# One layer-stack kernel: sliding-window attention outputs laid out by features, gates before the pooling map, norm factor rows by transposes

### What is the reference?

```python
def rmsnorm(x, g):
    xf = x.astype(jnp.float32)
    y = xf * lax.rsqrt(jnp.mean(xf * xf, axis=-1, keepdims=True) + EPS)
    return (y * g.astype(jnp.float32)).astype(x.dtype)

def swa_mixer(q, k, v, sinks):      # 8 query heads, 2 key heads of 64, window 128, blocks of 128
    ...
    s = jnp.where(valid[None, :, None, None], s, -jnp.inf)
    m = jnp.maximum(jnp.max(s, axis=-1, keepdims=True), sink)
    p = jnp.exp(s - m)
    denom = jnp.sum(p, axis=-1, keepdims=True) + jnp.exp(sink - m)
    o = jnp.einsum('bnhgqk,bnkhd->bnqhgd', p / denom, vw)
    return o.reshape(B, T, SWA_Q_DIM).astype(q.dtype)

def pool_mixer(u, w_group, scale):  # four groups of 128 features, trailing windows of 2, 4, 8, 16
    ...
    d = pooled - uf.reshape(B, T, POOL_GROUPS, POOL_GROUP_DIM)
    y = jnp.einsum('btgc,gcd->btgd', d, w_group.astype(f32)).reshape(B, T, POOL_DIM)
    return (y * scale.astype(f32)).astype(u.dtype)

def second_block(...):
        h = rmsnorm_2(x, norm_mix_pre[l])
        proj = h @ w_in[l]
        ...
        y_a = gla_mixer(...) @ w_branch_gla[l]
        y_b = swa_mixer(...) @ w_branch_swa[l]
        y_c = pool_mixer(p_u, pool_w[l], pool_scale[l]) @ w_branch_pool[l]
        gate = jax.nn.sigmoid(gates.reshape(B, T, N_BRANCHES, D_MODEL))
        merged = gate[:, :, 0] * y_a + gate[:, :, 1] * y_b + gate[:, :, 2] * y_c
        x = x + rmsnorm_2(merged @ w_out[l], norm_mix_post[l])
        h = rmsnorm_2(x, norm_ffn_pre[l])
        f = conv_ffn(h, ffn_w_up[l], ffn_conv_w[l], ffn_conv_b[l], ffn_w_down[l])
        x = x + rmsnorm_2(f, norm_ffn_post[l])
```

### What was edited?

In each sliding step the attention's output is now made two steps later, for that step's four score blocks alone, with features on the partitions: the values are the stationary operand and the turned probabilities the moving one. The reciprocals of the denominators are spread as rows by products with the identity, copied by ScalarE, and multiplied in by VectorE. The outputs by tokens and the sixteen transposes at the end go. The turned probabilities are kept for two steps instead of four. The first two gate units of the last merge go before the pooling map; from there each branch follows the gate two ahead of it. The norm's factor rows are made by transposes of the broadcast column instead of products with the identity; the refinement works in a PSUM bank, into which ScalarE writes a second copy of its guess. In the last feed-forward, the sum over features goes after the seventh of eight chunks of the first four units instead of after the eighth.

```diff
@@ -190,6 +191,9 @@
 
 
 MERGE = [("gate", 0)] + [(part, c + (part == "gate")) for c in range(DC) for part in ("gate", "branch") if c + (part == "gate") < DC]
+
+LAST_MERGE = [part for c in range(DC) for part in ([("gate", c + 2)] if c + 2 < DC else []) + [("branch", c)]]
+LAST_TAKEN = [part for c in range(DC) for part in [("branch", c)] + ([("gate", c + 2)] if c + 2 < DC else [])]
 
 UNITS = {
...
@@ -207,7 +211,9 @@
     "swa": fm("w_swa", 6),
     "pool": fm("w_pool", 4),
     "pool_map": [("four", "w_group", 0)],
-    **{f"merge{b}": [("out", f"w_{part}", 3 * c + b) for part, c in MERGE] for b in range(3)},
+    **{f"merge{b}": [("out", f"w_{part}", 3 * c + b) for part, c in MERGE] for b in range(2)},
+    "merge2_first": [("out", "w_gate", 3 * c + 2) for c in range(2)],
+    "merge2": [("out", f"w_{part}", 3 * c + 2) for part, c in LAST_MERGE],
     "block_out": fm("w_block_out", 8),
     "convffn": ffn_units("w_up2", "w_down2"),
...
@@ -244,9 +250,9 @@
             order += [("turned", n - 1, e) for e in range(2)]
         if n == 2:
             order += [("gla_y", head) for head in range(GLA_HEADS)]
-        if n in (5, 9):
-            order += [("out", n // 4 * 2 - 2 + s) for s in range(2)]
-    return order + [("y", c) for c in range(4)]
+        if n >= 2:
+            order.append(("out", n - 2))
+    return order
 
 
...
@@ -477,16 +483,16 @@
         log_p = near[:, 2:4, :]
 
         merged_sum, at = region(A, DC, T)
-        sprobT, _ = region(at, 4, 2, T)
         branch1, at = halves_of("branch1", at, 4)
         branch0, at = halves_of("branch0", at, 4)
         sprob, at = region(at, 2, 2, T)
-        osb, at = region(at, NT, T)
+        sprobT, at = region(at, 2, 2, T)
         pd, at = halves_of("pd", at - 8 * T, 4)
         branch2, _ = halves_of("branch2", at, 4)
         branch = [branch0, branch1, branch2]
         merged, _ = halves_of("merged", at - 16 * T, DC)
         g_low = tmp[0:16, 3, :]
+        share_rows = tmp[:, 2, :].rearrange("p (a b) -> p a b", a=2)
         w_gate_up = sb("w_gate_up", [16, 256])
         level_mask = sb("level_mask", [P, LEVELS - 1, P])
         tot16 = sb("tot16", [P, 2, NT])
...
@@ -875,8 +893,7 @@
                 else:
                     work.wait_free(pe, m + 1)
                 for t in range(NT):
-                    mm = nc.tensor.matmul(work.bank(m + 1)[:, t * P:(t + 1) * P], rs_col[:, t:t + 1].to_broadcast([P, P]), ident[:],
-                                          start=True, stop=True)
+                    mm = nc.tensor.transpose(work.bank(m + 1)[:, t * P:(t + 1) * P], rs_col[:, t:t + 1].to_broadcast([P, P]), ident[:])
                 mm.then_inc(work.full[(m + 1) % BANKS], 1)
 
...
@@ -1003,8 +1020,9 @@
             def ffn(stage, norm_stage, ahead):
 
                 u, g, _ = base[stage]
-                together(u, g, ahead, hn_in, hn_wait(norm_stage))
-                norm_sum(norm_stage)
+                together(u, g, ahead, hn_in, hn_wait(norm_stage), after={DC - 2: lambda: norm_sum(norm_stage)} if ahead == 4 else {})
+                if ahead < 4:
+                    norm_sum(norm_stage)
                 features(u + ahead, g + ahead, max(3 - ahead, 0))
                 factor_row(norm_stage)
...
@@ -1431,11 +1446,31 @@
                         if b == 0:
                             work.wait_done(pe, SW["gla_y", k])
                         elif b == 1:
-                            work.wait_done(pe, SW["y", k])
+                            work.wait_done(pe, SW["out", 4 + k])
                         else:
                             pe.wait_ge(branch_ready, POOL_ORDER.index(k) + 1)
                     mm = product(stream.bank(g)[:], weight(u, k * P), lambda p: branch[b][:, p, k, :], k == 0, k == 3)
                 mm.then_inc(stream.full[g % BANKS], 1)
+
+            def step_out(n):
+
+                two = n // 4
+                m = SW["out", n]
+                work.wait_free(pe, m)
+                pe.wait_ge(shares_ready, n + 1)
+                for s in range(2):
+                    for e in range(2):
+                        at = 4 * n + 2 * e + s
+                        nc.tensor.matmul(work.bank(m)[64 * e:64 * e + 64, s * P:(s + 1) * P], rden[:, at:at + 1].to_broadcast([P, 64]), ident[:],
+                                         start=True, stop=True)
+                for e in range(2):
+                    work.wait_done(pe, SW["turned", n, e])
+                keys = [(2 * two, P, 2 * P, 0), (2 * two + 1, 3 * P, P, P)] + ([(2 * two - 1, 0, P, 0)] if two else [])
+                for j, (key, lo, w, to) in enumerate(keys):
+                    for e in range(2):
+                        mm = nc.tensor.matmul(work.bank(m)[64 * e:64 * e + 64, 256 + to:256 + to + w], sv[:, key, 64 * e:64 * e + 64],
+                                              sprobT[:, n % 2, e, lo:lo + w], start=(j == 0), stop=(j == len(keys) - 1))
+                mm.then_inc(work.full[m % BANKS], 1)
 
             def swa():
                 g = base["swa"][1]
@@ -1487,30 +1522,9 @@
                             for t in range(NT):
                                 mm = nc.tensor.transpose(work.bank(m)[:, t * P:(t + 1) * P], go[:, t, head * P:(head + 1) * P], ident[:])
                             mm.then_inc(work.full[m % BANKS], 1)
-                    if n in (5, 9):
-                        for c in range(4):
-                            for e in range(2):
-                                work.wait_done(pe, SW["turned", n - 5 + c, e])
-                        for s in range(2):
-                            i = n // 4 * 2 - 2 + s
-                            m = SW["out", i]
-                            work.wait_free(pe, m)
-                            for c in range(4):
-                                for e in range(2):
-                                    for b in range(0 if i else 1, 2):
-                                        mm = nc.tensor.matmul(work.bank(m)[:, c * P + 64 * e:c * P + 64 * e + 64],
-                                                              sprobT[:, c, e, 256 * s + b * P:256 * s + b * P + P],
-                                                              sv[:, i - 1 + b, 64 * e:64 * e + 64], start=(b == 0 or i == 0), stop=(b == 1))
-                            mm.then_inc(work.full[m % BANKS], 1)
+                    if 2 <= n < SWA_STEPS + 2:
+                        step_out(n - 2)
                     put_beside(*second)
-                    if n == 10:
-                        pe.wait_ge(osb_ready, NT)
-                        for c in range(4):
-                            m = SW["y", c]
-                            work.wait_free(pe, m)
-                            for i in range(NT):
-                                mm = nc.tensor.transpose(work.bank(m)[:, i * P:(i + 1) * P], osb[:, i, c * P:(c + 1) * P], ident[:])
-                            mm.then_inc(work.full[m % BANKS], 1)
 
             def put_beside(part, c, i):
 
...
@@ -1559,6 +1573,8 @@
             gla()
             swa()
             merge(1)
+            for c in range(2):
+                merge_gate(2, c)
             pool_map()
             merge(2)
             block_out()
...
@@ -1573,12 +1589,14 @@
             steps = Steps(scalar, act_steps)
             calls = [0]
 
-            def rsqrt_guess(n):
+            def rsqrt_guess(n, stage=None):
 
                 calls[0] += 1
                 scalar.wait_ge(ms_ready, calls[0])
                 steps.did(nc.scalar.activation(ln_ms[:, 0:n], ms[:, 0:n], ACT.Ln))
                 steps.settle()
+                if stage:
+                    nc.scalar.activation(work.bank(base[stage][2] + 1)[:, 0:n], ln_ms[:, 0:n], ACT.Exp, scale=-0.5)
                 nc.scalar.activation(rs0[:, 0:n], ln_ms[:, 0:n], ACT.Exp, scale=-0.5).then_inc(rs_guessed, 1)
 
             def square(stage, c, src):
...
@@ -1979,17 +1997,22 @@
                         if part == "gate":
                             merge_gate(0, c)
                     if 1 <= n <= SWA_STEPS:
-                        two, c = divmod(n - 1, 4)
                         for e in range(2):
                             m = SW["turned", n - 1, e]
                             work.wait_full(scalar, m)
-                            if two:
-                                work.wait_full(scalar, SW["out", 1])
-                            nc.scalar.activation(sprobT[:, c, e, :], work.bank(m)[:], ACT.Copy).then_inc(work.done[m % BANKS], 1)
+                            if n >= 3:
+                                work.wait_full(scalar, SW["out", n - 3])
+                            nc.scalar.activation(sprobT[:, (n - 1) % 2, e, :], work.bank(m)[:], ACT.Copy).then_inc(work.done[m % BANKS], 1)
+                    if 2 <= n < SWA_STEPS + 2:
+                        m = SW["out", n - 2]
+                        work.wait_full(scalar, m)
+                        if n >= 4:
+                            work.wait_done(scalar, SW["out", n - 4])
```

(110 more changed lines are left out.)

### What does the profiler show before the change?

How to read it: one execution, slowest core, us unless ns; L and a number is a source line. 1 busy time by engine, 2 the same in 40 slices (tenths; PEclk the granted TensorE clock), 3 DMA queues, 4 the chain that set the end, 5 groups by cost and what they waited for, 6 DMA issues and landing times.

```text
span 2136.6 us, 25270 instructions
## 1 busy us (share of the span) xinstructions
PE 2070.0 (97%) x9743; PEld 1692.3 (79%) x9743; DVE 793.7 (37%) x1229; ACT 494.4 (23%) x948; POOL 1506.2 (70%) x807
## 2 busy tenths in 40 slices
PE   8999999999999999999999999999998988999997
PEld 6888888888877677888888877777887767888886
DVE  4342222211434564222211144854265245555201
ACT  6122111111333543111111232233111142222101
POOL 7787777787866426777777877543586756777775
PEclk9999999999999999999999999999999989999998
DMA  4232333333322102332333322111222312222232
GB/s 163 89 99 89 98 98 98 102 95 100 92 80 72 49 31 71 102 98 93 95 110 92 104 89 79 62 58 50 81 88 88 101 52 89 98 98 98 92 100 74
DMA packets 67553, 187.85 MB, mean 88 GB/s; under 512 B 6904, under 2 KB 20496, under 8 KB 67472
## 3 DMA queue, kind: packets, MB, share of 16 engines
q1 hardware_dynamic: 66272, 184.08, 26.9%
q10 hardware_dynamic: 1200, 2.63, 0.4%
HBM read 184.59 MB, written 2.10 MB: 87 GB/s over the span
## 4 chain that ended last, share of the span: by engine, by line
PE 91%; DVE 4%; ACT 2%; POOL 1%; DMA 1%; issue 0%; ACTq 0%; POOLq 0%; DVEq 0%
PE stream_bank L884 28%; PE stream_bank L885 28%; PE stream_bank L886 28%; PE stream_bank L1158 1%; PE work_bank L1501 1%; PE work_bank L878 1%; PE work_bank L1353 1%; PE work_bank L1460 0%; POOL s_ring_low L766 0%; PE work_bank L1395 0%; DVE s_hn L2096 0%; PE work_bank L866 0%; ACT s_arena L1793 0%; POOL s_ring_high L764 0%; ACT work_bank L1595 0%
## 5 line engine op out<-in xcount | busy, mean ns | idle before, releaser
L764 POOL TENSOR_TENSOR s_ring_high<-s_ring,s_zero 128x1024 fp32r<-128x1024 f32 (+2 forms) x361 | 653.7, 1811 | 549.1 <-DMA s_ring<-in_w_up 167.6
L766 POOL TENSOR_TENSOR s_ring_low<-s_ring,s_ring_high 128x1024 fp32r<-128x1024 f32 (+2 forms) x361 | 827.8, 2293 | 28.4
L884 PE MATMUL stream_bank<-s_hn,s_ring_high 128*128 128x512 f32 x1704 | 672.1, 394 | 10.5 <-DVE s_hn L2096 7.0
L885 PE MATMUL stream_bank<-s_hn,s_ring_high 128*128 128x512 f32 x1704 | 666.7, 391 | 0.0
L886 PE MATMUL stream_bank<-s_hn,s_ring_low 128*128 128x512 f32 x1704 | 666.6, 391 | 0.0
L884 PEld LDWEIGHTS stream_bank<-s_hn,s_ring_high 128*128 128x128 f32 x1704 | 321.6, 189 | 83.6 <-issue 11.4
L886 PEld LDWEIGHTS stream_bank<-s_hn,s_ring_low 128*128 128x128 f32 x1704 | 321.3, 189 | 68.8
L885 PEld LDWEIGHTS stream_bank<-s_hn,s_ring_high 128*128 128x128 f32 x1704 | 321.6, 189 | 66.3
L884 PE MATMUL stream_bank<-s_act,s_ring_high 128*128 128x512 f32 x528 | 205.4, 389 | 0.0
L885 PE MATMUL stream_bank<-s_act,s_ring_high 128*128 128x512 f32 x528 | 205.4, 389 | 0.0
L886 PE MATMUL stream_bank<-s_act,s_ring_low 128*128 128x512 f32 x528 | 205.4, 389 | 0.0
(11 more groups left out here) (406 smaller groups left out, 2275.8 us busy)
## 6 DMA issues: line engine op xcount, KB each, us to landing
s_ring<-in_w_up SPq DMA_DIRECT2D x132, 512.0 KB, 3.5
s_ring<-in_w_down SPq DMA_DIRECT2D x24, 512.0 KB, 3.5
s_ring<-in_w_merge SPq DMA_DIRECT2D x24, 512.0 KB, 3.5
s_ring<-in_w_down SPq DMA_DIRECT2D x24, 448.0 KB, 3.3
s_ring<-in_w_ple SPq DMA_DIRECT2D x20, 512.0 KB, 3.5
s_ring<-in_w_even SPq DMA_DIRECT2D x16, 512.0 KB, 3.6
s_ring<-in_w_odd SPq DMA_DIRECT2D x13, 512.0 KB, 3.5
s_ring<-in_w_gla SPq DMA_DIRECT2D x13, 512.0 KB, 3.3
```

The lines of the kernel that those rows point to most:

```text
L764: nc.gpsimd.tensor_tensor(hi, ring[:, s, 0:n], zero[:].to_broadcast([P, n]), ALU.add).then_inc(w_high, 1)
L766: nc.gpsimd.tensor_tensor(ring_low[:, s, 0:n], ring[:, s, 0:n], hi.bitcast(F32), ALU.subtract).then_inc(split_ready[s], 1)
L884: nc.tensor.matmul(o, w(0), x(0), start=start, stop=False)
L885: nc.tensor.matmul(o, w(0), x(1), start=False, stop=False)
```

### What were the times without the change?

| what | value |
|---|---|
| median of 3 runs | 2137.82 us (2134.81 to 2139.72) |
| profiled execution, its own time | 2138.43 us |
| its span in the trace | 2136.6 us |
| TensorE matmul busy | 2070.0 us (97%), 9743 instructions |
| TensorE weight load busy | 1692.3 us (79%) |
| GpSimd busy | 1506.2 us (70%) |
| VectorE busy | 793.7 us (37%) |
| ScalarE busy | 494.4 us (23%) |
| chain that ended last, by engine | TensorE 91%, VectorE 4%, ScalarE 2%, GpSimd 1%, DMA 1% |
| passes of 512 columns in that chain, in a run of them | 0.23 us each |
| the same right after the wait before the pooling map | 0.43 us each |
| mean granted TensorE clock | 0.987 |

### Faster or slower?

Change in run time: -0.74%.

The changed kernel takes 2124.2 us (median of 4 runs, 2121.9 to 2126.26) against 2138.77 us for the kernel before in its 4 runs (2134.81 to 2142.15): ratio 0.9926, 95% interval 0.9913 to 0.9939. That is 14.6 us less. The profiled executions are 2136.6 us before and 2124.5 us after, 12.1 us apart.

A forecast was written before the change was run, and what follows sets the result against it. TensorE, busy 97% of the span, was taken to bound the kernel, so its work and waits count. The terms 9 + 8 + 3 - 2 - 1.5 = 16.5 us gave 2121 us, between 2114 and 2130 us.

The forecast's parts named there:

- The mapping: Before the pooling map's last group: two gate units close TensorE's 7.1 us wait, 2 us more from faster products; 9 us gained.
- The end of the last merge: Last merge now ends in three short units, leaving less time to load the next weights; 1.5 us lost.
- The norm rows: Norm factor rows in ten stages: four transposes, 0.5 us, replace eight passes, 1.4 us; 8 us counted after a longer chain.
- the extra ScalarE exponential lengthens the chain: In three norm stages where TensorE waits for the factor, the added exponential lengthens the chain; so 8 us, not nine.
- The sum inside the lead: Last feed-forward: sum goes ahead of the last chunk's twelve products, 2.8 us, which run inside the 5.0 us wait; 3 us gained.
- The sliding steps: Sliding attention: new short passes against removed products and transposes lose 0 to 2 us; with bank waits, 2 us lost in all.
- The feared wait for the scores' exponentials: Sliding steps: a fifth bank per step makes TensorE wait for the scores' exponentials; counted within the 2 us lost.
- the way to the other side: Sliding steps: longer TensorE-ScalarE-VectorE round trip costs 2 to 3 us in each of eight, 20 us; kernel at 2143 us; slower 0.03.

### Why was the prediction nearly right?

The forecast was 2121 us, within 2114 to 2130; measured were 2124.2 us. The mechanism of the largest term was right. That the sum came out within 2 us is partly luck: three errors nearly cancelled (the merge's end took back twice what was reckoned, the norm's sum gained nothing, the sliding steps lost nothing), and in the norms a gain that wasn't foreseen made up for passes that gave less. The main cause of the gain is that TensorE waits less behind the sliding steps, and both waits less and works less in the norms: of the 12.1 us between the two profiled executions, 8.5 lie between the first score block and the second unit of the block's output projection, and 5.0 in the norm behind that projection and the start of the last feed-forward; the rest of the projection took 1.6 back. The largest single piece in the traces: two gate units ahead of the pooling map turned a 7.1 us wait into 0.35 us, and that part alone made the kernel 0.2 to 0.4% faster (2135.8 against 2142.5 us).

- **The mapping, 9 us forecast: right.** Put into the old kernel alone, the gates shortened the stretch with the map and the merges by 8.4 us, apart from what the new order costs at their end. Passes there then took 0.23 us; behind the old wait eight of them had run at half the clock, 0.43 us each, and the clock no longer fell there.
- **The end of the last merge, 1.5 us lost forecast: the right mechanism, half the size.** Three short units at the end leave less time to load the projection's weights. The wait for its second unit's weights grew by 1.5 us as reckoned, from 1.6 to 3.1 us. But it also dropped the clock to half in the products behind it, another 1.6 us. Moving the last gate unit back to its old place gave both back: the wait was 1.6 us, the granted clock over the next 5.3 us was 1.00 instead of 0.68, and the kernel's ratio to the old one was 0.9895 instead of 0.9926. The forecast counted the clock at the wait that closes and forgot it at the wait that opens.
- **The norm rows, 8 us forecast: the passes gave less than reckoned, and one mechanism was missed.** Nine microseconds were counted for the passes, with 0.5 us for a row of four transposes. The 1.4 us for a row before was a mean over seven rows of 1.05 us and three of 2.1 at half the clock; a row of transposes took 0.60 us at full clock and 1.0 to 1.1 at half, and TensorE's time on the ten rows fell by 6.5 us, from 13.6 to 7.1; timed, the kernel with rows by transposes alone was 5 to 10 us faster. The step that failed is "the extra ScalarE exponential lengthens the chain". It does cost 0.12 us, but the refinement that it makes possible in PSUM shortens the chain by more: VectorE's four-element instructions took 1.8 to 2.2 us when they met a GpSimd pass with all inputs in SBUF, 0.17 us with one input in PSUM. That refinement alone cut TensorE's waits for the factor to 4.3 us (9.3 us in the old kernel, 7.1 to 7.3 in three others with the old refinement) and made the kernel 0.2 to 0.4% faster, 4 to 9 us, of which its trace places 2.7.
- **The sum inside the lead, 3 us forecast: wrong.** The lead is the first four units of the last feed-forward, and the norm's sum was to go ahead of their last chunk. The step that failed is that the last chunk's products "run inside the 5.0 us wait". They do, but the wait isn't the limit. The lead's four units hold all four ring slots, so the fifth unit's load starts only with the last chunk, and its split ends the wait: 5.45 us with the sum inside the lead, 3.07 us with it behind. With the sum put back behind the lead the kernel was no slower (ratio to the old kernel 0.9918, against 0.9926 with it inside), and the stretch from the feed-forward's first product to its fifth unit was 0.9 to 1.3 us shorter. Also, the 5.0 us rested on one execution in which two of three refinement steps met a GpSimd pass; in three other kernels with the refinement in SBUF the same wait was 2.9 us.
- **The sliding steps, 2 us lost forecast: they lost nothing.** The outputs in each sliding step alone changed nothing that the timing shows (ratio 0.9998, 0.9987 to 1.0009), and the stretch from the first score block to the wait before the map was 1.4 us shorter. The 80 passes over the values were priced at up to 0.15 us each, 12 us; they took 8.8 us. The feared wait for the scores' exponentials didn't come: with the steps alone TensorE waited 0.2 us in all eight steps together, and that for the denominators' reciprocals. So the way to the other side, 2 to 3 us of waiting in each step, fell too.

Four parts tried alone on the old kernel (the gates ahead of the map, the refinement in PSUM, the rows by transposes, the outputs in each step) gave, by their ratios and 2142 us, 6.4, 6.9, 7.9 and 0.4 us, 21.6 us together, against some 16 us for the whole by its ratio. Part of the difference can be in the stretch in front of the feed-forward's fifth unit, where each shorter chain meets the same weights: 31.1 us with the old refinement, 30.0 with the new, 31.1 to 31.5 with all parts in. The rest may lie within the intervals, each 2 to 3 us wide to either side; how much overlap there is was not settled.

### What carries over to other kernels?

Before hiding a chain behind other work, ask what the next unit would wait for if the chain took no time: here it was a ring slot that the hiding work itself held. Count the clock at a wait that opens as at one that closes: 1.5 us more of waiting cost 3.1 us here. Give the small VectorE steps of an exposed chain one operand in PSUM when GpSimd is busy for most of the span.

### What did the runs show of the hardware?

- A VectorE instruction over 128 x 4 elements with all inputs in SBUF, 0.16 us by itself, took 1.84 and 2.19 us when it started inside GpSimd passes of 1.89 and 2.34 us, and ended with them. With one input in PSUM it took 0.17 us inside such a pass.
- Waits close to each other in length differed in what followed. After 1.60 to 1.84 us for the weights of the projection's second unit (four executions) the clock stayed at 2.4 GHz; after 2.15 us (one, with the refinement alone) and 3.12 to 3.13 us (three) it fell to 1.2 GHz for a while, and the rest of the projection took 46.1 to 46.2 instead of 44.5 to 44.6 us.
- One execution isn't a kernel: from the start to the first score block the eight profiled ones took 1421.6 to 1430.5 us. The four without transposes average 1428.1 us and the four with them 1424.8, in line with 0.45 us for each of six of the seven rows in it, but the scatter is larger than that.
